# Weight units 24 to 239 loaded four at a time instead of two at a time

## The edit

Units 24 to 239 are laid out in groups of four, 32 KB in one run per partition. A group comes in two transfers of 2 MB, one for the even and one for the odd partitions. The ring stays as it is, 12 slots; it now holds three groups, each with one semaphore. A group is loaded once all four slots are free. Units 2 to 23 still come as pairs, the last 40 alone.

```diff
+QUAD_FROM, QUADS, PARTS = 24, RAW // 4, 2
...
-    pairs = stream[2:SINGLE_FROM].reshape(SINGLE_FROM // 2 - 1, 2, P, UNIT)
-    pairs = pairs.reshape(-1, 2, P // 2, 2, UNIT).transpose(0, 3, 2, 1, 4)
+    pairs = stream[2:QUAD_FROM].reshape(-1, 2, P // 2, 2, UNIT).transpose(0, 3, 2, 1, 4)
+    quads = stream[QUAD_FROM:SINGLE_FROM].reshape(-1, 4, P // PARTS, PARTS, UNIT).transpose(0, 3, 2, 1, 4)
...
+        quad_full = [sem(f"quad_full{n}") for n in range(QUADS)]
...
+            if u >= QUAD_FROM:
+                turn, slot = divmod((u - QUAD_FROM) // 4, QUADS)
+                return quad_full[slot], 16 * PARTS * (turn + 1)
...
+            def load_quad(quad):
+                first = QUAD_FROM + 4 * quad
+                for u in range(first, first + 4):
+                    free(u)
+                slot = first % RAW
+                for part_ in range(PARTS):
+                    sp.dma_start(raw[part_:P:PARTS, slot:slot + 4, :], w_quads[quad, part_]).then_inc(quad_full[quad % QUADS], 16)
...
-            for pair in range(PAIRS, SINGLE_FROM // 2):
+            for pair in range(PAIRS, QUAD_FROM // 2):
                 load_pair(pair)
+            for quad in range((SINGLE_FROM - QUAD_FROM) // 4):
+                load_quad(quad)
```

More of the change, by code:

```diff
@@ L111 @@
 assert SINGLE_FROM % RAW == 0
+QUAD_FROM, QUADS, PARTS = 24, RAW // 4, 2
+assert QUAD_FROM % RAW == 0
 FLIGHT = {u: 5 if u < N - 24 else 4 if u < N - 12 else 3 for u in range(SINGLE_FROM, N)}
@@ L191, in weight_stream @@
     singles = np.concatenate([stream[:2], stream[SINGLE_FROM:-2]])
-    pairs = stream[2:SINGLE_FROM].reshape(SINGLE_FROM // 2 - 1, 2, P, UNIT)
-    pairs = pairs.reshape(-1, 2, P // 2, 2, UNIT).transpose(0, 3, 2, 1, 4)
-    return singles, np.ascontiguousarray(pairs), last
+    pairs = stream[2:QUAD_FROM].reshape(-1, 2, P // 2, 2, UNIT).transpose(0, 3, 2, 1, 4)
+    quads = stream[QUAD_FROM:SINGLE_FROM].reshape(-1, 4, P // PARTS, PARTS, UNIT).transpose(0, 3, 2, 1, 4)
+    return singles, np.ascontiguousarray(pairs), np.ascontiguousarray(quads), last
 def core_masks(core):
@@ L227, in given @@
         return nc.dram_tensor(name, list(shape), F32, kind="ExternalInput").ap()
-    w_pairs, w_singles = given("w_pairs", SINGLE_FROM // 2 - 1, 2, P // 2, 2, UNIT), given("w_singles", N - SINGLE_FROM, P, UNIT)
+    w_quads = given("w_quads", (SINGLE_FROM - QUAD_FROM) // 4, PARTS, P // PARTS, 4, UNIT)
+    w_pairs, w_singles = given("w_pairs", QUAD_FROM // 2 - 1, 2, P // 2, 2, UNIT), given("w_singles", N - SINGLE_FROM, P, UNIT)
     w_last = [given(f"w_last{i}", P, n) for i, (at, n) in enumerate(LAST_PIECES)]
@@ L1289 @@
     conv_w, conv_b = np.asarray(conv_w)[0], np.asarray(conv_b)[0]
-    singles, pairs, last = weight_stream(w_in, np.asarray(w_a)[0], np.asarray(w_b)[0], np.asarray(w_out)[0], np.asarray(w_up)[0],
+    singles, pairs, quads, last = weight_stream(w_in, np.asarray(w_a)[0], np.asarray(w_b)[0], np.asarray(w_out)[0], np.asarray(w_up)[0],
                            np.asarray(w_down)[0])
@@ L1315 @@
         maps.append({
-            **{f"w_last{i}": piece for i, piece in enumerate(last)}, "w_pairs": pairs, "w_singles": singles, "params": params, "w_gate": w_gate, "b_gate": b_gate, "b_av": b_av, "sink_rows": sink_rows,
+            **{f"w_last{i}": piece for i, piece in enumerate(last)}, "w_pairs": pairs, "w_quads": quads, "w_singles": singles, "params": params, "w_gate": w_gate, "b_gate": b_gate, "b_av": b_av, "sink_rows": sink_rows,
             "x_token": np.ascontiguousarray(every), "token_on": on, "att_mask": att,
```

## What the kernel has to compute

```python
def hybrid_layer(h, ...):                      # D_MODEL 2048, D_FF 5632
    z = rmsnorm(h, g_pre_mix) @ w_in + b_in    # mq mk mv mi mf mo aq ak av ga gb
    hm = mlstm_chunkwise(mq, mk, mv, mi, log_sigmoid(mf))
    ya = norm(hm) * mh_norm * sigmoid(mo)
    yb = swa_sink_attention(aq, ak, av, sinks)
    y = (sigmoid(ga) * (ya @ w_a) + sigmoid(gb) * (yb @ w_b)) @ w_out
    h = h + rmsnorm(y, g_post_mix)
    return h + rmsnorm(conv_ffn(rmsnorm(h, g_pre_ffn), w_up, conv_w, conv_b, w_down), g_post_ffn)
```

## Where the time went without the edit

| | us |
|---|---|
| time, median of 3 runs | 881.88 |
| lowest run | 881.49 |
| profiled execution, its span (slowest core) | 881.6 |
| spans of the eight cores | 879.4 to 881.6 |
| TensorE matmul busy | 733.6 (83%) |
| VectorE busy | 179.0 (20%) |
| ScalarE busy | 92.8 (11%) |
| DMA, mean rate over the span | 338 GB/s, 297.73 MB |
| chain that ended last, DMA / TensorE | 55% / 40% |

### Its profile

One profiled execution on the slowest core, in us unless ns is written; L12 is line 12 of the kernel. 1 busy time (PEld: TensorE's weight loads), 2 busy tenths in 40 slices (PEclk: granted clock), 3 DMA queues, 4 the chain that ended last, 5 costly groups with the idle time before them and its releaser, 6 DMA issues.

```text
span 881.6 us, 11694 instructions; the slowest of 8 cores (879.4 to 881.6 us)
## 1 busy us (share of the span) xinstructions
PE 733.6 (83%) x4241; PEld 313.2 (36%) x4241; DVE 179.0 (20%) x494; ACT 92.8 (11%) x234; POOL 7.1 (1%) x28
## 2 busy tenths in 40 slices
PE   3999999999999988777776996887787877667897
PEld 2356555553333344322222342222132322010565
DVE  0340243233101110021112312222222222000001
ACT  4010023110111000020001110000000000000000
POOL 2000000000000000000000000000000000000000
PEclk9999999999999999989997999889989888565999
DMA  8999999999999999999999999999999999999996
GB/s 266 344 351 343 340 345 339 343 342 348 346 346 345 343 336 348 349 345 345 348 336 345 345 350 342 346 345 337 346 349 346 336 346 336 344 347 339 316 333 214
DMA packets 26587, 297.73 MB, mean 338 GB/s; under 512 B 4759, under 2 KB 5340, under 8 KB 5732
## 3 DMA queue, kind: packets, MB, share of 16 engines
q1 hardware_dynamic: 25808, 295.85, 97.5%
q10 hardware_dynamic: 724, 1.14, 0.5%
HBM read 296.70 MB, written 0.26 MB: 337 GB/s over the span
## 4 chain that ended last, share of the span: by engine, by line
DMA 55%; PE 40%; DVE 2%; issue 1%; SPq 1%; ACT 1%; DVEq 0%; ACTq 0%
DMA raw<-w_pairs 40%; PE ps_acc L1017 23%; DMA raw<-w_singles 12%; PE ps_fold L1079 3%; PE ps_x L1207 3%; PE ps_x L1180 2%; PE ps_x L1031 2%; DMA x_tok<-x_token 1%; PE ps_x L1028 1%; DMA raw<-w_last 1%; PE ps_x L1095 1%; PE ps_x L1053 1%; SPq L447 1%; PE ps_x L1272 0%; PE ps_x L1274 0%
## 5 line engine op out<-in xcount | busy, mean ns | idle before, releaser
L1017 PE MATMUL ps_acc<-raw,op_x 128*34 128x512 f32 x704 | 182.2, 657 | 52.2 <-DMA raw<-w_pairs 48.6
L1017 PE MATMUL ps_acc<-raw,xn 128*34 128x512 f32 x576 | 136.1, 605 | 5.1 <-DMA raw<-w_pairs 4.1
L767 DVE COPY folded_in<-ps_acc 34x512 f32<-34x512 f32 (+2 forms) x59 | 39.9, 676 | 359.4 <-PE ps_acc L1017 260.9
L1017 PEld LDWEIGHTS ps_acc<-raw,op_x 128*34 128x34 f32 x704 | 43.0, 119 | 160.8 <-issue 159.8
L1014 PE MATMUL ps_acc<-raw,g_op 128*32 128x512 f32 x264 | 52.6, 872 | 28.3 <-DMA raw<-w_singles 23.0
L565 ACT COPY folded_in<-ps_acc 34x512 f32<-34x512 f32 (+2 forms) x59 | 33.3, 565 | 381.4 <-PE ps_acc L1017 282.1
L1079 PEld LDWEIGHTS ps_fold<-fold_two,folded_in 128*128 128x128 f32 x416 | 55.2, 206 | 50.3 <-issue 50.1
L1017 PE MATMUL ps_acc<-raw,op_b 128*34 128x512 f32 x256 | 63.0, 631 | 10.9 <-DMA raw<-w_pairs 10.9
L1079 PE MATMUL ps_fold<-fold_two,folded_in 128*128 128x34 f32 x416 | 60.9, 294 | 1.3 <-DVE folded_in L767 1.3
L1017 PEld LDWEIGHTS ps_acc<-raw,xn 128*34 128x34 f32 x576 | 31.0, 113 | 75.5 <-issue 74.4
L1017 PE MATMUL ps_acc<-raw,op_a 128*34 128x512 f32 x128 | 30.9, 624 | 13.7 <-DMA raw<-w_pairs 7.2
(11 more groups left out here) (235 smaller groups left out, 457.1 us busy)
## 6 DMA issues: line engine op xcount, KB each, us to landing
raw<-w_pairs SPq DMA_DIRECT2D x238, 1024.0 KB, 26.5
raw<-w_singles SPq DMA_DIRECT2D x40, 1024.0 KB, 12.2
x_tok<-x_token SPq DMA_DIRECT2D x2, 1024.0 KB, 10.3
raw<-w_last SPq DMA_DIRECT2D x1, 1152.0 KB, 9.7
raw<-w_last SPq DMA_DIRECT2D x2, 384.0 KB, 7.6
x_last<-x_token ACTq DMA_DIRECT2D x1, 512.0 KB, 11.0
params<-params ACTq DMA_DIRECT2D x1, 265.0 KB, 13.7
w_gate_in<-w_gate ACTq DMA_DIRECT2D x1, 128.0 KB, 17.3
```

Source lines behind the costliest of these rows:

```text
L767: nc.vector.tensor_copy(folded_in[64:64 + r, n % 2, 0:width], ps_acc[n % 2][64:64 + r, 0:width]).then_inc(evac_down, 1)
L1017: last = nc.tensor.matmul(acc[64 * half:64 * half + NQ, :], operand[name][:, k, :], w_k, start=(k < 2), stop=(k >= KT - 2))
```

## A guess before measuring

The prediction took the DMA engines as the bound, counted no gain from larger transfers, and added 1 to 2 us of queue gaps to 881.9 us, giving 883.0 us, range 877 to 892.

## On the chip

The edit cost 0.77% of the run time.

The changed kernel takes 891.87 us (median; 886.97 the fastest run) against 882.68 us for the kernel before. The ratio is 1.0077, 95% interval 1.0061 to 1.0093: 6.8 us slower, with an interval of 5.4 to 8.2 us. That is a real loss, well under 2%. In some executions of either kernel the cores of a die show a lower clock and the time is some per cent longer, 6 of the 17 here; the ratio compares the others, so its 6.8 us is less than the distance of the two medians.

What follows compares the result with a forecast made beforehand.

Steps and rivals of the forecast that it cites:

- the sum: Whole kernel: 881.9 us plus 1 to 2 us of gaps gives 883 us; within 2% was given 0.91.
- The bound: Over the stretch of the changed transfers, DMA engines, not TensorE, are the limit: busy 1.00 at 343 to 345 GB/s.
- No gain from larger transfers: Units 24 to 239: half the transfers and 32 KB runs move the same bytes no faster; no gain counted.
- the way to 900 us: From 88 to 290 us and at VectorE waits, drifting engines run dry, about 1 us for each of some 18 groups.
- A gap of perhaps 1 us once or twice: At 90 to 110 us, waiting for two more units costs about 6 us of 6.9 to 10.4 us queued.
- the pair's own 6.1 us: Time to move one pair, 2.1 MB at 343 GB/s, subtracted from issue-to-landing time to get queued work.
- Another gap of up to 1 us: At the change to single units, four singles wait for one group of four, which may cost up to 1 us.
- 881.9 us: Starting time of the whole kernel in the forecast, to which 1 to 2 us of gaps was added.

## Looking back

### Why the prediction gave the right kind of result and too small a size

The main cause: the kernel is bound by its DMA engines, and with slots of the weight ring reused and awaited four at a time these ran dry around 110, 205 to 225 and 745 to 760 us, 4.8 us per core on average against 0.4 before. The kernel took 6.8 us longer (5.4 to 8.2). With groups of four kept only for the middle units, away from those places, the difference was -1.3 us (-3.5 to +0.7). The forecast was a loss of 1 to 2 us in a range of 877 to 892 us; the 891.87 us lie just inside that range, and the sum missed most of the loss.

**The bound held.** The prediction took the DMA engines as the limit, busy 1.00 at 343 to 345 GB/s for most of the kernel. The one variant that kept their queue full matched the kernel before, and the six that let it run empty somewhere, the changed kernel among them, were 1.8 to 6.8 us slower.

**No gain from larger transfers: held.** It was argued from single units, with runs of 8 KB, which moved the same bytes per busy share as the pairs with 16 KB. Putting the groups back to 16 KB runs in 1 MB transfers left the loss at 6.0 us, and packets fell by a third in the changed kernel without a higher rate. Nor did the 16 engines drift apart ahead of every group, which the prediction named as the way to 900 us: between the gaps, from 120 to 200 us, they were idle 0.2 us per core. The Trainium skill, "DMA: Bandwidth & Descriptors", section Bandwidth, advises batching to 1 MiB or more; the weight transfers of both kernels are at or above that size, and the step from 1 to 2 MB brought nothing that these runs can show.

**The size of the loss failed, in three steps.**

1. "A gap of perhaps 1 us once or twice" while TensorE is the slower side. It measured 2.6 us per core: 0.6 around 110 us and 2.0 between 200 and 230. Two things were missing. The prediction counted time from issue to landing as queued work, all but the pair's own 6.1 us. But a part of it is a delay in which this load moves nothing: on core 3 a group issued at 210.7 us into an empty queue had no packet started before 213.0, and single units issued at 754.0 us began after 756.5. The Trainium skill, "DMA: Bandwidth & Descriptors", section Anatomy of one DMA, puts a fixed cost of about 2.0 us on a transfer issued by the gpsimd path, mostly after the last byte; these loads are issued by SyncE, and the 2.3 us of the trace lie ahead of the data. The larger omission was TensorE. Where it waited for whole groups it was busy 34.5 instead of 39.2 us between 130 and 170 us, so it fell behind and the slots came free late. Two kernels with the same 1 MB transfers and the same reuse by fours show it: with whole groups awaited, TensorE was busy 35.6 us there and the engines were idle 2.8 us from 200 to 230 us; with landing awaited by pairs, 39.7 us and 0.0. The second of them still lost 2.3 us, with 1.0 us of idle around 110.

2. "Another gap of up to 1 us" at the change to single units. It measured 2.2 us of idle per core (0.4 before), and 3.9 us on one core, and by what closing it gave back it was the costlier place. The single units after the groups wait for the unit five places ahead to land. Single units 241 to 244 may not go out until the last group has landed, so that only unit 240, 1 MB, stood behind it. Freed of that one wait, they closed the gap and took back 3.8 us; pairs instead of groups for the 12 units ahead of the singles took back 5.0 us. The prediction had seen the wait and gave it up to 1 us without a sum. But one unit is only about 3 us of work, and the engines were mostly idle for longer than that. The 16 engines do not finish together: on one core their mean share was 0.80 from 750.0 to 752.5 us and 0.27 from 752.5 to 755.0, around the landing of the last group at 753.9, and what was issued at 754.0 moved only after 756.5. The Trainium skill, same page, section Why a DMA increments its semaphore by 16 and not by 1, says that the engines finish independently and only the full count means landed. The trace agrees.

3. The slowest core. The prediction added idle time to 881.9 us as if all cores shared it. In the profiled execution the mean span rose by 2.7 us, the slowest by 8.4, and the eight drew 12.2 us apart, from 2.2. The same shows over the runs of two of the variants: with reuse by fours and landing by pairs the mean of the cores rose by 0.2 us and the slowest by 2.3, with the singles freed of their wait by 1.3 and 2.9. The gaps were not equal on all cores, and cores with full queues moved faster meanwhile. From 755 to 760 us, cores 3, 2, 4 and 7 of the changed kernel, each on its own time:

```profile
755.00:760.00 5.00, 5.00 (x28) 2.37 (x24) 1.38 (x5) 0.00 (x0) 0.00 (x0) 0.50 0.70 238
...
755.00:760.00 5.00, 5.00 (x26) 1.99 (x29) 2.19 (x8) 0.91 (x2) 0.00 (x0) 0.50 1.01 400
...
755.00:760.00 5.00, 3.31 (x20) 1.79 (x24) 0.56 (x3) 0.00 (x0) 0.00 (x0) 0.72 0.53 180
...
755.00:760.00 5.00, 3.59 (x36) 0.74 (x28) 0.14 (x1) 1.25 (x2) 0.00 (x0) 1.00 1.02 411
```

In the kernel before, core 2 moved 341 GB/s in that stretch at the same share of 1.01. So bytes that cores 3 and 4 did not ask for went in part to others; that the mean rose by less than the 4.8 us of idle fits it. The Trainium skill, "HBM Reference", section Specifications (TRN2), says that two cores share a memory domain and that one alone gets more than its half. The rows of cores 3 and 2 agree, if these are such a pair; core 7 moved 411 GB/s beside a core 6 that had full queues itself (375 at 1.00), and core 5, beside core 4, only 349 at 0.95. Which core gains is not shown.

What stays open. The last gap has three prices, 3.6 us between two kernels with groups from unit 108 on, one up to the singles and one with pairs for the last 12 units, 3.8 with the singles freed in the changed kernel and 5.0 with pairs ahead of them there; within their intervals these may be one. What makes one core the slowest is not settled either. In the profiled execution it was core 4, with 4.4 us of idle time in the three places, while core 0 had 6.4 us and ended 8 us earlier. Cores 4 and 5 fell behind from 350 to 740 us, with their engines busy 1.00 throughout: they moved 343 and then 341 GB/s where the other six moved 344 to 347. No run explains that. A kernel that awaits whole groups but reuses slots by pairs was not tried.

### What to carry to other kernels

In a stream that is bound by its DMA engines, a ring is worth what is still queued when the next load goes out, and both the unit of reuse and the unit of landing take from that: 12 slots in three groups leave at times only one group in flight. Look for gaps in stretches of 2 to 5 us at the places where the consumer is saturated and where the load pattern changes, since slices of 22 us hide them. A wait that names "the load k units ahead" changes its meaning when the loads grow: five units ahead had been a pair, and became the whole last group.

### What the runs showed that was not expected

- While the queues of cores 3 and 4 were dry (238 and 180 GB/s), cores with full queues moved up to 411 GB/s, against 341 on core 2 in the same stretch of the kernel before. With such gaps the spread between cores grew (879.4 to 881.6 us became 877.8 to 890.0) more than their mean.
- A load issued into an empty queue moved no data for 2.3 us or more (issue at 210.7, no packet until 213.0), and again some 2.5 us (754.0 to 756.5), both on core 3. On core 0 it was about 1.5 us (issue at 210.7, first packets between 212.0 and 212.5).
- Two thirds of the packets (17,946 instead of 26,587) for the same bytes made no measurable difference to the rate.
- TensorE's clock fell where it had to wait: with whole groups awaited, the granted clock from 130 to 170 us was 0.91 in the mean on core 3 and 0.96 on the other seven, a mix of the levels 2.4 and 1.2 GHz, where it had been 1.00 on all eight with pairs. What this adds to the waits was not measured.
